# Expert rows on one core: the rows for the dots run 48 rather than 32 rows ahead of the rows for the sums

## The chip, the core and the metric

The kernel runs on one core of a Trainium2 chip. The metric is device time in microseconds (us). The core has five engines that run their own instruction lists in order and meet only at semaphores: TensorE (PE, matmuls), VectorE (DVE), ScalarE (ACT), GpSimd (POOL, which here issues the gathers) and SyncE (SP, which issues the other loads).

## What is computed

The reference is a chain of two transformer blocks on 256 tokens of width 1024. The change touches only the expert layer at its end, `peer`. For each token, 8 heads pick 16 of 16384 experts each, so 128 experts per token; each expert has a row of 1024 numbers in `peer_u` and one in `peer_v`:

```python
def one_block(args):
    xt, et, gt = args          # 128 tokens, their 128 experts each, the gates
    u = expert_u[et]
    v = expert_v[et]
    act = jax.nn.gelu(jnp.einsum('tnd,td->tn', u, xt)) * gt
    return jnp.einsum('tn,tnd->td', act, v)
```

So for every chosen expert one row of `u` is fetched and multiplied with the token (a dot), the dot goes through gelu and is multiplied with the gate (a weight), and then one row of `v` is fetched and added to the token's result with that weight (a sum). The result is added to `x`, and a small gated embedding follows.

## The kernel before

The 256 tokens are two tiles of 128 (t = 0, 1). A "row" here is one gather of 128x1024 numbers (512 KB): for one tile and one of the 128 choices n, the row of each of the 128 tokens. There are 256 rows for dots (dot row r = 128 t + n, kind 0) and 256 rows for sums (sum row r, kind 1). They are handled in 8 steps q of 32 rows: step q has the dot rows 32q to 32q+31, that is two heads of one tile.

The order of the gathers is the table GATHERS, and GpSimd issues them in that order (L499 to L512). Before the change it is: dot rows 0 to 31; then pairs, dot row r followed by sum row r-32; then the sum rows 224 to 255 alone. The gather at place g of the table goes to buffer g % 16 (GBUF = 16), and waits until the gather 16 places earlier has been used: a dot row when VectorE has taken its dot (semaphore row_read), a sum row when TensorE has added it (row_summed). The first gather of a step waits also for the chosen experts (eidx_ready).

VectorE (L2264 to L2284) takes the dots in order (expert_dot, L2199). Between them, before the dots 0, 8 and 16 of step q, it runs the three parts of choose(q+1), which pick the experts of the next step. After the 32 dots of step q it runs expert_weights(q) (L2213): this waits for the semaphore gelu, which ScalarE raises, and makes the weights.

ScalarE (L854 to L863) does for each q: gate_exp(q+1), which loads the table for exp; expert_gelu(q) (L806), which loads the table for gelu and waits for the 32 dots of step q; and spread(q) (L812), which makes for each sum row of the step a 128x128 diagonal matrix with its weights:

```python
for n in range(s * SLICE, (s + 1) * SLICE):
    if not by_pe((1, t, n)):
        continue
    k = SUMMED[PLACE[1, t, n]] - 1
    if k >= DIAGS:
        act.wait_ge(sem("row_summed"), k - DIAGS + 1)
```

There are DIAGS = 8 such matrices (cB), used in turn, so the matrix of sum row k is made only after TensorE has added sum row k-8. The last one of spread(q), for row 32q+31, waits for sum row 32q+23, and ScalarE comes to expert_gelu(q+1) after that.

TensorE adds a sum row with sum_row (L1401): matmuls of the diagonal with the row into M (L1408). Before sum row 128 it waits for x_ready (L1443): VectorE must have added tile 0's result M to x (peer_done(0), L2233), and ScalarE does embed_square(0) before it starts spread(4). The embedding of tile 0 (embed_proj, embed_turn, embed_gate on TensorE, embed_norm, embed_turned, embed_add on VectorE, embed_sigmoid on ScalarE) is set between the rows at places written out by hand. At the end, where only sum rows are left, VectorE adds every second one itself (expert_sum, L2202) and TensorE the others; by_pe says which.

Of the kernel before, what the change touches and what calls it, by code (L numbers as in the profile page):

```python
# [14 lines left out]
TT = TOK // P  # L15
# [13 lines left out]
NSEL = H * PK  # L29
# [11 lines left out]
SLICE = HEADS * PK  # L41
SLICES = H // HEADS
STEPS = TT * SLICES
# [67 lines left out]
def signal(name, i):  # L111
# [5 lines left out]
    if name in SPLIT:  # L117
# [2 lines left out]
    return f"raw_free{h % RING}", h // RING + 1  # L120


GATHERS = [(kind, q // SLICES, q % SLICES * SLICE + n) for step in range(STEPS + 1) for n in range(SLICE)
           for kind, q in ((0, step), (1, step - 1)) if 0 <= q < STEPS]
PLACE = {row: g for g, row in enumerate(GATHERS)}


def by_pe(row):

    kind, t, n = row  # L130
    return kind == 1 and not (t == TT - 1 and n >= NSEL - SLICE and n % 2 == 0)


READ = [sum(not by_pe(row) for row in GATHERS[:g + 1]) for g in range(len(GATHERS))]
SUMMED = [sum(by_pe(row) for row in GATHERS[:g + 1]) for g in range(len(GATHERS))]


def row_used(row):

    g = PLACE[row]  # L140
    return ("row_summed", SUMMED[g]) if by_pe(row) else ("row_read", READ[g])
# [30 lines left out]
def build(nc, A, out):  # L172
    with ExitStack() as ctx:
        sems = {}

        def sem(name):
            if name not in sems:
                sems[name] = ctx.enter_context(nc.semaphore(name))
            return sems[name]
# [254 lines left out]
        def _(pool):  # L434
            def load(dst, src, name):
                pool.dma_start(dst, src).then_inc(sem(name), 16)  # L436
# [61 lines left out]
            load(wproj, A["w_ple_proj"], "l_proj")  # L498
            for g, row in enumerate(GATHERS):  # L499
                kind, t, n = row  # L500
# [4 lines left out]
                if g >= GBUF:  # L505
                    what, count = row_used(GATHERS[g - GBUF])
                    pool.wait_ge(sem(what), count)
# [954 lines left out]
        def _(dve):  # L1462
# [589 lines left out]
            for g in range(2):  # L2052
                n = TURN0["conv_tok"] + g
# [25 lines left out]
            for nb in range(2):  # L2079
                n = slice(nb * 512, (nb + 1) * 512)  # L2080
# [87 lines left out]
            def choose(q, part):  # L2168

                t, s = divmod(q, SLICES)  # L2170
                h = slice(s * HEADS, (s + 1) * HEADS)
                if part == 0:
                    dve.wait_ge(m_free, SPARE0["psc"] + q + 1)
                    key_top(t, 2 * HEADS * s, 2 * HEADS)
                elif part == 1:
                    pairs(HEADS * s, HEADS)
                    pair_top(HEADS * s, HEADS)
                else:
                    places(HEADS * s, HEADS)
                    sub_key(0, HEADS * s, HEADS)  # L2180
                    sub_key(1, HEADS * s, HEADS)
                    V.scalar_tensor_tensor(out=eidx[:, t, s * SLICE:(s + 1) * SLICE],
                                           in0=i12[:, 0, h, :].rearrange("p h k -> p (h k)"), scalar=float(NKEYS),
                                           in1=i12[:, 1, h, :].rearrange("p h k -> p (h k)"),
                                           op0=ALU.mult, op1=ALU.add).then_inc(sem("eidx_ready"), 1)
                    link(V.tensor_copy(gmax[:, h], topv[:, h, 0]))
                    V.tensor_tensor(topv[:, h, :], topv[:, h, :], bcast(gmax[:, h], 2, PK),
                                    ALU.subtract).then_inc(sem("topv"), 1)

            def row_in(row):  # L2190

                g = PLACE[row]
                dve.wait_ge(sem(f"row{g % GBUF}"), 16 * (g // GBUF + 1))
                return rowbufs[g % GBUF]

            def expert_dot(t, n):

                row = row_in((0, t, n))
                V.scalar_tensor_tensor(out=row, in0=row, scalar=1.0, in1=G[:, t, :, :], op0=ALU.mult, op1=ALU.mult,  # L2199
                                       accum_out=dots[:, t, n:n + 1]).then_inc(sem("row_read"), 1)  # L2200

            def expert_sum(t, n):  # L2202

                row = row_in((1, t, n))
                if n == NSEL - SLICE:
                    ins = V.tensor_scalar(T[:, :, :], row, actv[:, t, n:n + 1], None, ALU.mult)
                else:
                    dve.wait_ge(sem("row_read"), READ[PLACE[1, t, n - 2]])
                    ins = V.scalar_tensor_tensor(out=T[:, :, :], in0=row, scalar=actv[:, t, n:n + 1], in1=T[:, :, :],
                                                 op0=ALU.mult, op1=ALU.add)  # L2210
                ins.then_inc(sem("row_read"), 1)

            def expert_weights(q):  # L2213

                t, s = divmod(q, SLICES)
                h, n = slice(s * HEADS, (s + 1) * HEADS), slice(s * SLICE, (s + 1) * SLICE)
                dve.wait_ge(sem("gate_exp"), q + 1)
                link(V.tensor_reduce(gsum[:, h], topv[:, h, :], AX_X, ALU.add))
                link(V.reciprocal(grec[:, h], gsum[:, h]))
                link(V.tensor_tensor(gateT[:, t, n].rearrange("p (h k) -> p h k", h=HEADS), topv[:, h, :],  # L2220
                                     bcast(grec[:, h], 2, PK), ALU.mult))
                dve.wait_ge(sem("gelu"), q + 1)
                V.tensor_tensor(actv[:, t, n], actv[:, t, n], gateT[:, t, n], ALU.mult).then_inc(sem("weighted"), 1)
                dve.wait_ge(sem("weighted"), q + 1)

            def peer_done(t):

                x = xs[:, t, :].rearrange("p (a n) -> p a n", a=2)
                if t == TT - 1:
                    dve.wait_ge(sem("row_read"), READ[-1])  # L2230
                    link(V.tensor_tensor(x, x, T[:, :, :], ALU.add))
                dve.wait_ge(sem("row_summed"), SUMMED[PLACE[1, t, NSEL - 1]])
                V.tensor_tensor(x, x, M[:, :, :], ALU.add).then_inc(sem("x_ready"), 1)  # L2233

            def embed_norm(t):
                dve.wait_ge(sem("norm_std"), 7 + t)
                V.reciprocal(rstd[:, t:t + 1], std[:, t:t + 1]).then_inc(sem("norm_rstd"), 1)

            def embed_turned(t):

                dve.wait_ge(sem("x_turned"), t + 1)
                src = (T[:, :, :], G[:, 1, :, :])[t]
                for g in range(2):
                    c = slice(4 * g, 4 * g + 4)
                    ins = V.tensor_tensor(hT[:, c, t * P:(t + 1) * P], src[:, g, :].rearrange("p (c n) -> p c n", c=4),
                                          bcast(ncols[:, 6, c], 2, P), ALU.mult)
                ins.then_inc(sem("x_cols"), 1)

            def embed_add(t):
                dve.wait_ge(sem("proj_done"), t + 1)  # L2250
                for nb in range(2):
                    n = slice(nb * 512, (nb + 1) * 512)
                    dve.wait_ge(sem("ple_sig"), 2 * t + nb + 1)
                    V.tensor_tensor(sig[:, t, n], G[:, 0, nb, :], sig[:, t, n], ALU.mult).then_inc(sem("proj_read"), 1)
                    dve.wait_ge(sem("proj_read"), 2 * t + nb + 1)
                    V.tensor_tensor(xs[:, t, n], xs[:, t, n], sig[:, t, n], ALU.add).then_inc(sem("out_done"), 1)
# [7 lines left out]
            for q in range(STEPS):  # L2264
                t, s = divmod(q, SLICES)
                for n in range(SLICE):
                    if n in (0, 8, 16) and q + 1 < STEPS:
                        choose(q + 1, n // 8)
                    if (q, n) == (5, 4):
                        peer_done(0)  # L2270
                    elif (q, n) == (5, 12):
                        embed_norm(0)
                    elif (q, n) == (5, 20):
                        embed_turned(0)
                    elif (q, n) == (7, 4):
                        embed_add(0)
                    expert_dot(t, s * SLICE + n)
                expert_weights(q)
            for n in range(NSEL - SLICE, NSEL, 2):
                expert_sum(TT - 1, n)  # L2280
            peer_done(1)
            embed_turned(1)
# [80 lines left out]
```

## Time and profile before

| | |
|---|---|
| median of 3 runs | 1802.79 us (1793.71 to 1805.16) |
| profiled execution, own time | 1804.62 us |
| its span, first to last instruction | 1802.8 us |
| busy: PE, DVE, ACT, POOL | 1564.2, 1063.0, 512.1, 505.2 us |
| first gather issued, last gather issued | 1093.80, 1767.32 us from the span's start |

The expert rows take the time from 1093.80 us to shortly before the end; the last gather is followed by its transfer, its sum and the embedding of tile 1. The time around the span is 1804.62 - 1802.8 = 1.8 us.

### The profile page before, as it was taken

The numbers are of one execution on the slowest core, as the hardware profiler recorded it, in microseconds if no ns is written. First come the engines' busy times: TensorE is split into PE (matmuls) and PEld (weight loads), VectorE is DVE, ScalarE is ACT, GpSimd is POOL, SyncE is SP. The second block draws the span as 40 slices with busy tenths as digits, with TensorE's granted clock in tenths as the row PEclk, the third lists the DMA queues.
The fourth block names the chain that finished last, engine by engine and source line by source line (L and its number), as shares of the span: only waits on it lengthen the run. The fifth ranks groups of instructions, "written<-read, shape, count | busy, mean of one in ns | idle before, by whom it ended". The sixth has DMA issues, their size and how long they took to land.

```text
span 1802.8 us, 19964 instructions
## 1 busy us (share of the span) xinstructions
PE 1564.2 (87%) x7959; PEld 1110.8 (62%) x7959; DVE 1063.0 (59%) x1835; ACT 512.1 (28%) x683; POOL 505.2 (28%) x555
## 2 busy tenths in 40 slices
PE   4988689999999999998999999397777776987787
PEld 3867589988988799887876669342222223442234
DVE  1453565645457565544596658965666666675453
ACT  2440145433432445433421221122122112212111
POOL 2000000000000000000000005557777776777771
PEclk7998899999999999998999999689999998999999
DMA  9537655556657555554432257989999999999994
GB/s 339 181 141 289 244 214 184 176 196 223 245 178 257 194 216 179 191 190 159 147 107 80 87 193 291 418 340 418 418 417 418 418 419 375 416 418 417 418 418 172
DMA packets 114886, 486.80 MB, mean 270 GB/s; under 512 B 12152, under 2 KB 12320, under 8 KB 98544
## 3 DMA queue, kind: packets, MB, share of 16 engines
q0 software_dynamic: 77200, 282.18, 39.0%
q1 hardware_dynamic: 37600, 203.44, 31.6%
q8 instruction: 58, 0.95, 0.2%
q14 instruction: 28, 0.23, 0.0%
HBM read 484.51 MB, written 1.06 MB: 269 GB/s over the span
## 4 chain that ended last, share of the span: by engine, by line
PE 51%; POOL 17%; DVE 13%; DMA 10%; issue 7%; ACT 2%; SPq 0%; POOLq 0%; DVEq 0%; ACTq 0%
PE G L883 21%; PE G L893 19%; POOL late L509 8%; POOL mod L509 4%; DMA ybuf<-in_peer_u,mod 3%; DMA ring<-in_wpack 3%; POOL arena L509 3%; POOL ybuf L509 2%; PE M L1408 2%; DVE wlo L1496 2%; DMA ybuf<-in_peer_v,mod 1%; PE G L921 1%; PE T L883 1%; PE G L1278 1%; DVE mod L2199 1%
## 5 line engine op out<-in xcount | busy, mean ns | idle before, releaser
L1496 DVE TENSOR_TENSOR wlo<-ring,whi 128x2048 fp32r<-128x2048 f32 x120 | 275.0, 2292 | 285.5 <-ACT whi L531 285.1
L531 ACT ACTIVATE whi<-ring 128x2048 fp32r<-128x2048 f32 x120 | 229.4, 1911 | 342.9 <-PE G L893 181.6
L1408 PE MATMUL M<-late,cB 128*128 128x512 f32 x480 | 231.7, 612 | 44.4 <-DMA late<-in_peer_v,mod 44.4
L2199 DVE SCALAR_TENSOR_TENSOR late<-late,G 128x1024 f32<-128x1024 f32 x128 | 154.4, 1219 | 101.2 <-DMA late<-in_peer_u,mod 101.1
L1408 PEld LDWEIGHTS M<-late,cB 128*128 128x128 f32 x480 | 83.8, 189 | 190.0 <-DMA late<-in_peer_v,mod 119.7
L822 ACT ACTIVATE cB<-consts,mod 128x128 f32<-128x128 f32 x240 | 90.2, 398 | 350.7 <-PE M L1408 347.5
L1408 PE MATMUL M<-mod,cB 128*128 128x512 f32 x240 | 121.3, 634 | 39.9 <-DMA mod<-in_peer_v,mod 25.5
L509 POOL DMA_INDIRECT late<-in_peer_v,mod x128 | 122.6, 958 | 39.4 <-issue 35.4
L509 POOL DMA_INDIRECT late<-in_peer_u,mod x128 | 121.0, 946 | 43.1 <-issue 36.6
L1408 PEld LDWEIGHTS M<-mod,cB 128*128 128x128 f32 x240 | 43.3, 197 | 114.9 <-DMA mod<-in_peer_v,mod 63.6
L883 PE MATMUL G<-hTh,whi 128*128 128x256 f32 x760 | 108.6, 286 | 0.0
L883 PE MATMUL G<-hTl,whi 128*128 128x256 f32 x760 | 108.3, 286 | 0.0
L883 PE MATMUL G<-hTh,wlo 128*128 128x256 f32 x760 | 107.7, 285 | 0.0
L883 PEld LDWEIGHTS G<-hTh,whi 128*128 128x128 f32 x760 | 99.6, 195 | 0.1
L883 PEld LDWEIGHTS G<-hTl,whi 128*128 128x128 f32 x760 | 99.6, 195 | 0.0
L883 PEld LDWEIGHTS G<-hTh,wlo 128*128 128x128 f32 x760 | 99.2, 194 | 0.0
L2199 DVE SCALAR_TENSOR_TENSOR mod<-mod,G 128x1024 f32<-128x1024 f32 x64 | 76.3, 1218 | 31.9 <-DMA mod<-in_peer_u,mod 31.5
L893 PE MATMUL G<-whi,fl 128*128 128x512 f32 x320 | 87.9, 396 | 1.9 <-DVE wlo L1496 1.9
L893 PE MATMUL G<-whi,fh 128*128 128x512 f32 x320 | 88.2, 397 | 0.0
L436 POOL DMA_DIRECT2D arena<-in_norm_g x4 | 2.1, 536 | 297.6 <-DVE arena L1779 156.7
L921 PE MATMUL G<-ring,cB 128*32 128x128 f32 x1024 | 42.8, 338 | 38.7 <-DMA ring<-in_wpack 38.7
L509 POOL DMA_INDIRECT mod<-in_peer_u,mod x64 | 60.1, 939 | 45.4 <-issue 18.0
(385 smaller groups left out, 2534.2 us busy)
## 6 DMA issues: line engine op xcount, KB each, us to landing
ring<-in_wpack SPq DMA_DIRECT2D x192, 1024.0 KB, 5.2
mod<-in_ada_b POOLq DMA_DIRECT2D x4, 512.0 KB, 8.9
arena<-in_norm_g POOLq DMA_DIRECT2D x4, 512.0 KB, 7.8
late<-in_peer_u,mod POOLq DMA_INDIRECT x128, 7.8
late<-in_peer_v,mod POOLq DMA_INDIRECT x128, 7.8
xs<-in_x SPq DMA_DIRECT2D x1, 1024.0 KB, 13.2
arena<-in_wsT POOLq DMA_DIRECT2D x1, 1024.0 KB, 8.1
mod<-in_bs POOLq DMA_DIRECT2D x1, 1024.0 KB, 12.5
```

The source lines that it names most:

```text
L436: pool.dma_start(dst, src).then_inc(sem(name), 16)
L509: nc.gpsimd.indirect_dma_start(out=rowbufs[j].rearrange("p a n -> p (a n)"), out_offset=None, in_=(A["peer_u"], A["peer_v"])[kind], in_off ...
L531: nc.scalar.activation(whi[:, q % 2, :], ring[:, raw % RING, :], ACT.Copy).then_inc(hi_done, 1)
L822: nc.scalar.activation(diags[:, k % DIAGS, :], ident, ACT.Copy, scale=actv[:, t, n:n + 1]).then_inc(sem("diag_made"), 1)
L883: ins = nc.tensor.matmul(dst, lhs(k), rhs(k), start=(first and k == 0), stop=(last and k == DC - 1))
L893: ins = nc.tensor.matmul(dst, lhs(t, k0 + k), w[:, :, k, :], start=(first and n + k == 0), stop=(last and n == 2 and k == 3))
L921: ins = nc.tensor.matmul(dst, cB[:, k, 0:32], w[:, :, k, :, r], start=(k == 0), stop=(k == DC - 1))
L1278: ins = nc.tensor.matmul(G[:, b % 2, t, :], xT[:, k, t * P:(t + 1) * P], w[:, k, :], start=(k == 0), stop=(k == 3))
L1408: ins = nc.tensor.matmul(M[:, nb, :], diags[:, k % DIAGS, :], rowbufs[g % GBUF][:, nb, :], start=(n == 0), stop=(n == NSEL - 1))
L1496: V.tensor_tensor(wlo[:, q % 2, :], ring[:, raw % RING, :], whi[:, q % 2, :].bitcast(F32), ALU.subtract).then_inc(raw_free[raw % RING], 1)
L2199: V.scalar_tensor_tensor(out=row, in0=row, scalar=1.0, in1=G[:, t, :, :], op0=ALU.mult, op1=ALU.mult, accum_out=dots[:, t, n:n + 1]).then_ ...
```

## The change

The table GATHERS is written in another form with a lead of LEAD = 48 rows: dot rows 0 to 47; then pairs, dot row r followed by sum row r-48; then the sum rows 208 to 255 alone, of which VectorE takes every second one (24 instead of 16, from n = TAIL = 80 of tile 1). The number of gathers, of buffers (16) and of diagonals (8) stays. VectorE's steps for tile 0's result are moved 12 or 16 dots later in its list: peer_done(0) from dot row 164 to 176, embed_norm(0) from 172 to 188, embed_turned(0) from 180 to 196, embed_add(0) from 228 to 244. The lists of ScalarE and of TensorE keep their order, apart from the rows that VectorE takes at the end.

```diff
-GATHERS = [(kind, q // SLICES, q % SLICES * SLICE + n) for step in range(STEPS + 1) for n in range(SLICE)
-           for kind, q in ((0, step), (1, step - 1)) if 0 <= q < STEPS]
+LEAD = SLICE + 16
+TAIL = NSEL - LEAD
+GATHERS = [(kind, i // NSEL, i % NSEL) for r in range(TT * NSEL + LEAD) for kind, i in ((0, r), (1, r - LEAD))
+           if 0 <= i < TT * NSEL]
...
-    return kind == 1 and not (t == TT - 1 and n >= NSEL - SLICE and n % 2 == 0)
+    return kind == 1 and not (t == TT - 1 and n >= TAIL and n % 2 == 0)
...
-                if n == NSEL - SLICE:
+                if n == TAIL:
...
-                    if (q, n) == (5, 4):
+                    if (q, n) == (5, 16):
                         peer_done(0)
-                    elif (q, n) == (5, 12):
+                    elif (q, n) == (5, 28):
                         embed_norm(0)
-                    elif (q, n) == (5, 20):
+                    elif (q, n) == (6, 4):
                         embed_turned(0)
-                    elif (q, n) == (7, 4):
+                    elif (q, n) == (7, 20):
                         embed_add(0)
...
-            for n in range(NSEL - SLICE, NSEL, 2):
+            for n in range(TAIL, NSEL, 2):
                 expert_sum(TT - 1, n)
```

GpSimd before, from the first gather of step 1 (dot row 32) on; mod, late, arena and ybuf are the places that hold the 16 row buffers, in_peer_u rows are for dots and in_peer_v rows for sums:

```order
L509 DMA mod<-in_peer_u,mod 128x1024 [waits row_read,eidx_ready]
L509 DMA mod<-in_peer_v,mod 128x1024 [waits row_read]
L509 DMA mod<-in_peer_u,mod 128x1024 [waits row_read]
L509 DMA mod<-in_peer_v,mod 128x1024 [waits row_read]
L509 DMA late<-in_peer_u,mod 128x1024 [waits row_read]
```

And the same place now:

```order
L511 DMA mod<-in_peer_u,mod 128x1024 [waits row_read,eidx_ready]
L511 DMA mod<-in_peer_u,mod 128x1024 [waits row_read] x3
L511 DMA late<-in_peer_u,mod 128x1024 [waits row_read] x8
L511 DMA arena<-in_peer_u,mod 128x1024 [waits row_read] x2
L511 DMA ybuf<-in_peer_u,mod 128x1024 [waits row_read] x2
L511 DMA mod<-in_peer_u,mod 128x1024 [waits row_read]
L511 DMA mod<-in_peer_v,mod 128x1024 [waits row_read]
```

The first sum row moved from behind dot row 32 to behind dot row 48, and every later sum row stands 16 dot rows further back.

VectorE before, around peer_done(0) (L2233) in step 5; L2199 is a dot, L2113 the end of the first part of choose(6), rowN the semaphore of buffer N:

```order
L2113 MAX_INDEX mod<-mod,late 128x8 [waits dve_step] x4
L2199 SCALAR_TENSOR_TENSOR mod<-mod,G 128x1024 [waits row0,dve_step]
L2199 SCALAR_TENSOR_TENSOR mod<-mod,G 128x1024 [waits row2]
L2199 SCALAR_TENSOR_TENSOR late,mod<-late,G 128x1024 [waits row4]
L2199 SCALAR_TENSOR_TENSOR late,mod<-late,G 128x1024 [waits row6]
L2233 TENSOR_TENSOR xs<-xs,M 128x1024 [waits row_summed]
L2199 SCALAR_TENSOR_TENSOR late,mod<-late,G 128x1024 [waits row8]
```

And now (L2235 is peer_done(0), L2201 a dot, L2184 to L2189 the end of the third part of choose(6)):

```order
L2184 SCALAR_TENSOR_TENSOR mod<-mod 128x32 [waits dve_step]
L2188 COPY small<-mod 128x2
L2189 TENSOR_TENSOR mod<-mod,small 128x32 [waits dve_step]
L2235 TENSOR_TENSOR xs<-xs,M 128x1024 [waits row_summed]
L2201 SCALAR_TENSOR_TENSOR mod<-mod,G 128x1024 [waits row0]
L2201 SCALAR_TENSOR_TENSOR mod<-mod,G 128x1024 [waits row2]
L2201 SCALAR_TENSOR_TENSOR late,mod<-late,G 128x1024 [waits row4]
```

It moved from behind four dots of step 5 to behind sixteen, with the third part of choose(6) straight ahead of it.

## Rows read from the trace of the kernel before

**Rows 1.** The page's part 2: GB/s moved in 40 slices of 45.07 us.

```profile
GB/s 339 181 141 289 244 214 184 176 196 223 245 178 257 194 216 179 191 190 159 147 107 80 87 193 291 418 340 418 418 417 418 418 419 375 416 418 417 418 418 172
```

**Rows 2.** Timeline, GpSimd: start, us, line, gather, [idle before <- what ended it].

```profile
1169.85 0.94 POOL L509 DMA_INDIRECT mod<-in_peer_u,mod  x1 [4.51 <-DVE mod L2199]
1182.89 0.94 POOL L509 DMA_INDIRECT mod<-in_peer_v,mod  x1 [12.11 <-PE M L1408]
...
1201.96 0.94 POOL L509 DMA_INDIRECT mod<-in_peer_u,mod  x1 [0.31 <-issue]
...
1239.98 0.93 POOL L509 DMA_INDIRECT ybuf<-in_peer_u,mod  x1 [0.30 <-issue]
1241.22 0.94 POOL L509 DMA_INDIRECT ybuf<-in_peer_v,mod  x1 [0.31 <-issue]
...
1509.73 0.94 POOL L509 DMA_INDIRECT mod<-in_peer_v,mod  x1 [6.43 <-PE M L1408]
...
1767.32 0.94 POOL L509 DMA_INDIRECT ybuf<-in_peer_v,mod  x1 [0.30 <-issue]
```

**Rows 3.** Timeline, ScalarE, same columns: the end of spread(0), and of spread(5).

```profile
1230.15 0.40 ACT L822 ACTIVATE cB<-consts,mod 128x128 f32<-128x128 f32 x1 [3.00 <-PE M L1408]
1230.57 1.28 ACT L804 ACT_TABLE_LOAD   x1
1232.11 1.28 ACT L810 ACT_TABLE_LOAD   x1
1248.15 0.23 ACT L810 ACTIVATE mod<-mod 128x32 f32<-128x32 f32 x1 [14.76 <-DVE ybuf L2199]
...
1638.63 1.26 ACT L837 ACTIVATE arena<-T,small 128x512 f32<-128x512 f32 x2
```

**Rows 4.** The page's part 5: diagonals, busy, mean ns, idle before, what ended it.

```profile
L822 ACT ACTIVATE cB<-consts,mod 128x128 f32<-128x128 f32 x240 | 90.2, 398 | 350.7 <-PE M L1408 347.5
```

**Rows 5.** Timeline, TensorE: sums of rows, four matmul records to a row.

```profile
1228.13 1.98 PE L1408 MATMUL M<-ybuf,cB 128*128 128x512 f32 x4 [1.42 <-DMA ybuf<-in_peer_v,mod]
...
1248.18 1.98 PE L1408 MATMUL M<-ybuf,cB 128*128 128x512 f32 x4 [0.58 <-DMA ybuf<-in_peer_v,mod]
...
1505.82 5.35 PE L1408 MATMUL M<-mod,cB 128*128 128x512 f32 x8 [13.28 <-ACT cB L822]
1511.01 3.60 PE L1408 MATMUL M<-late,cB 128*128 128x512 f32 x8
...
1776.86 1.98 PE L1408 MATMUL M<-ybuf,cB 128*128 128x512 f32 x4 [0.50 <-DMA ybuf<-in_peer_v,mod]
```

**Rows 6.** Timeline, VectorE: dots (L2199), starts of the parts of choose, peer_done(0).

```profile
1168.35 1.22 DVE L2199 SCALAR_TENSOR_TENSOR mod<-mod,G 128x1024 f32<-128x1024 f32 x1
...
1169.49 1.22 DVE L2199 SCALAR_TENSOR_TENSOR mod<-mod,G 128x1024 f32<-128x1024 f32 x1
...
1179.60 0.19 DVE L2131 CAST mod<-mod 128x64 f32<-128x64 uint32 x1
...
1184.36 1.22 DVE L2199 SCALAR_TENSOR_TENSOR mod<-mod,G 128x1024 f32<-128x1024 f32 x1
...
1207.06 0.18 DVE L2137 TENSOR_SCALAR mod<-mod 128x32 uint32<-128x32 uint32 x1
...
1212.68 1.21 DVE L2199 SCALAR_TENSOR_TENSOR mod<-mod,G 128x1024 f32<-128x1024 f32 x1
...
1248.93 0.87 DVE L2111 MAX8 mod<-arena 128x8 f32<-128x128 f32 x4
...
1253.74 1.22 DVE L2199 SCALAR_TENSOR_TENSOR mod<-mod,G 128x1024 f32<-128x1024 f32 x1
...
1501.38 1.22 DVE L2233 TENSOR_TENSOR xs<-xs,M 128x1024 f32<-128x1024 f32 x1
```

**Rows 7.** Windows: stretch, length, busy PE PEld DVE ACT POOL, granted clock, DMA share, GB/s.

```profile
1492.00:1506.00 14.00, 0.72 (x3) 0.21 (x2) 12.01 (x41) 3.34 (x7) 8.55 (x10) 0.63 1.03 418
...
1512.00:1530.00 18.00, 18.00 (x50) 8.39 (x49) 11.49 (x30) 3.21 (x8) 13.16 (x15) 1.00 0.98 377
```

## Prediction, made before the changed kernel was run

> **What bounds the kernel now.** I read the page first for where the time is, then the lists of GpSimd, ScalarE, TensorE and VectorE in order of time, asking at each engine what it waits for. In the page's slices the expert rows (from the 26th slice on) move 416 to 419 GB/s, with two dips, 340 and 375 [rows 1]: the stage is one long run of transfers, and only a dip or a later end can change the time. The list of GpSimd says the same in its own way. A gather follows the last one after 1.24 us (1239.98, 1241.22), with an idle of 0.30 us that nothing ended; 512 gathers at that pace are 635 us. What differs is that pace broken by a buffer that is not free: 12.11 us for a sum at 1182.89, 6.43 us at 1509.73, both ended by TensorE, and 4.51 us at 1169.85 for a dot [rows 2]. So an engine other than GpSimd matters only where it frees a buffer later than 16 gathers (19.8 us) after its issue. That is the measure for everything below.
>
> Next, how late the engines are. ScalarE finishes the last diagonal of spread(0) at 1230.15, loads two tables, and then waits 14.76 us, ended by VectorE's dot, before the gelu of step 1 [rows 3]. That number is the reserve that this change spends: ScalarE reaches the gelu before its dots are there. It reaches it only after the diagonals, and the diagonals wait for TensorE: 347.5 of the 350.7 us that ScalarE is idle ahead of them were ended by a sum [rows 4].
>
> **The change, part 1: the wait that is added.** The last diagonal of step q waits for sum row 32q+23. With a lead of 32 this row is fetched behind dot row 32q+55, eight dots before the end of step q+1; with 48 it is fetched behind dot row 32q+71, eight dots *after* the end. VectorE, at the end of step q+1, waits for the gelu; behind that wait stand choose(q+3) and all later dots, which free the buffers that GpSimd needs. The sum rows come 16 pairs later, 16 x 2.48 = 39.7 us; the reserve is 14.8 us; so VectorE waits some 25 us in the weights of a step, where now it waits for nothing.
>
> What reaches GpSimd is less. I count from the issue of dot row 63 (the last of step 1). Sum row 23 is issued 17 places on, at 17 x 1.24 = 21.1. From issue to the start of its sum takes 6.96 us, as sum row 31 did (1241.22 to 1248.18) [rows 2, 5]: 28.1. From the start of that sum to the last diagonal is 2.02 us (1228.13 to 1230.15) [rows 3, 5]: 30.1. From there until both tables are loaded, 1232.11 + 1.28 - 1230.15 = 3.24 us: 33.3. From the gelu to the first part of the next choose 0.78 us (1248.15 to 1248.93): 34.1. That part takes 4.81 us (1248.93 to 1253.74): 38.9. From the start of the released dot to the issue of the gather that waits for it 1.50 us (1168.35 to 1169.85) [rows 2, 3, 6]: 40.4. This gather, dot row 72, stands 18 places behind dot row 63 and would have gone at 22.3. The stall is **18.1 us**.
>
> Nothing hides it: GpSimd's pace is the stage's pace, and after the stall it cannot go faster than 1.24. It comes at the end of each step whose gelu stands behind a spread and has eight more dot rows after it: steps 1 to 6, six times. In step 6 there is no choose left (4.81 less), but embed_sigmoid(0) stands ahead of the gelu, a table (1.28) and two activations (1.26) [rows 3], 2.54 more: 15.8. Step 7 is free: its spread needs sum row 207, which directly follows the last dot row, and the few us by which VectorE starts its sums late lie within the 19.8 us of the buffers. Sum: 5 x 18.1 + 15.8 = **106.3 us**.
>
> The Trainium skill (ScalarE: Activation LUTs, What ACT_TABLE_LOAD costs) puts a switch of tables at 2.66 us, a load of 1283 ns and a drain of 1380 ns. The trace has the load at 1.28 us and no drain after the first one, since the second load starts 1.54 us after the first with the exp in between [rows 3]; after the second load a drain would be hidden now. By the page's figure, with a drain on the second load alone, the sum would be 6 x 1.38 = 8 us higher, an estimate.
>
> **Part 2: the start.** Up to place 48 of the table nothing changes; there a gather waits for dot row 32 until 1169.85 in both kernels. Then before, the next gather waited for the first sum until 1182.89, and place 64 went at 1201.96 [rows 2]. Now this buffer holds a dot row. Dots 32 to 39 were fetched 9 and more places (11 us) earlier, so they are in memory, and take 1.14 us each (1168.35 to 1169.49), so until 1177.5; the second part of choose(2) takes 4.76 us (1179.60 to 1184.36); dot row 40 starts at 1182.3, and its buffer lets place 56 go at 1183.8, where it could have gone at 1179.8: a stall of 4.0. Eight dots on, at 1191.4, the third part takes 5.62 us (1207.06 to 1212.68) [rows 6]; dot row 48 starts at 1197.0, and place 64 goes at 1198.5 instead of 1193.7, a stall of 4.8. Against 1201.96 the start gains **3.5 us**: more dots ahead means that VectorE's choosing is no longer covered by sum rows.
>
> **Part 3: the crossing to tile 1.** Now 6.43 - 0.30 = 6.1 us are lost, because peer_done(0) stands four dots into step 5 while sum row 128 has long landed [rows 2]. After the change peer_done(0) follows dot row 175 and 5.62 us of choose(6). From its start to TensorE's first sum 4.44 us pass (1501.38 to 1505.82), and the first two sums take 5.35 [rows 5, 6]. From the issue of dot row 175: 7.0 landing, 1.1 dot, 5.6, 4.4, 2.7 = 20.8; the buffer of sum row 128 (3 places on) is asked for at 19 x 1.24 = 23.6. The stall goes: **-6.1 us** (bounds: -6.1 and 0, should the margin of 3 us not hold). The other moved steps of VectorE keep their distance to the sums and cost nothing: embed_turned(0) now comes after a stall, but the sums it would hold back are fetched after the same stall.
>
> **Part 4: the end.** The last sum row takes 9.54 us from issue to sum (1767.32 to 1776.86), against 6.96 for one 45 places after a stall [rows 2, 5]: the queue grows slowly over 200 us. With a stall 96 places before the end it has not grown: **-2.6 us**. The tail of 48 rows shared out keeps its pace: each engine gets every second row as before.
>
> Sum: +106.3 - 3.5 - 6.1 - 2.6 = +94.1. The profiled execution took 1804.6 us, 1.8 above the median; so 1898.7 for it, and **1897 us** for the median.
>
> **Rivals.** (a) *The reserve is not spent: not slower.* If ScalarE comes to the gelu in time in spite of the later sums, only parts 2 and 3 are left: 1802.8 - 3.5 - 6.1 = 1793 us, within what a measurement can tell from no change (1%). The point from which it decides is the lead: each row of lead costs 2.48 us, so VectorE begins to wait at 32 + 14.8 / 2.48 = 38 rows and GpSimd at 48 - 18.1 / 2.48 = 40.7. A lead of 48 lies seven rows beyond. For it speaks only that VectorE waits for no gelu now; against it the 347.5 us [rows 4].
> (b) *TensorE stays slow after each stall.* Each stall leaves TensorE idle some 15 us. After its 13.28 us idle at the crossing the granted clock of the stretch was 0.63, two sums took 5.35 us instead of 3.60, and from 1512 on the clock was 1.00 again [rows 5, 7]: off the path. Were it to stay at the lower of its two levels (1.2 of 2.4 GHz), a row would take about 3.5 us instead of the 2.48 between two sum rows: 32 x 1.0 = 33 us per step, of which the buffers hide 11, and 6 x 22 = 130 us would come on top: 2030 us. The Trainium skill (TensorE: Matmul & The Clock Gate, HAM oscillation) tells of just such a loop, in which every wait for data drops the clock and every piece runs cold; the trace has the drop, but also the quick return, so it gets a small chance.
> (c) *The buffers hide nothing.* If all 25 us pass through six times: 150 - 12 = +138, 1941 us.
>
> **How the numbers follow.** Forecast 0.90, (a) 0.05, (b) 0.03, (c) 0.02. The forecast's own range: the latency in the stall lies between 6.96 and 9.54 or, from a queue just emptied, about 2 less, so -2 to +2.6 six times, -12 to +16; the crossing 0 to +6. That is 1885 to 1919; I give 1882 to 1917. Faster by over 1% is not in any case, since all that the change could regain is the 11.8, 6.1 and 4.2 us of stalls: 0.01. Within 1%: 0.05. Slower: 0.94.
>
> **What will show it.** The line of the weights' last multiplication on VectorE should carry six waits of some 25 us, ended by ScalarE's gelu, where now it has none; GpSimd should stand 18 us ahead of dot rows 72, 104, 136, 168, 200 and a little less ahead of 232, ended by a dot; the slices should show six dips; the 12.11 and 6.43 us should be gone, with two of 4 to 5 us near 1180 and 1194. The prediction is wrong if ScalarE's gelu still waits for VectorE.

## The result and the profile after

The changed kernel took 1893.77 us in the median of 10 runs (1890.18 to 1900.42), the kernel before 1794.96 us in the runs beside it: a ratio of 1.0542, 95% interval 1.0516 to 1.0568, 5.4% slower. The forecast was 1897 us. The profiled execution took 1891.01 us.

The GB/s of the page's 40 slices (47.2 us each) for the changed kernel, to be read beside [rows 1]:

```profile
GB/s 335 162 139 306 223 224 178 185 194 278 179 226 210 224 182 194 183 173 158 112 78 111 165 404 417 382 253 418 258 417 257 418 260 418 262 417 277 418 418 195
```

Where there were two dips there are six deep ones, 253 to 277, in every second slice: one for each of the steps 1 to 6. GpSimd's timeline shows what they are; here are the first gather, the gathers behind an idle of over 4.2 us, and the last gather:

```profile
1084.06 1.01 POOL L511 DMA_INDIRECT mod<-in_peer_u,mod  x1 [16.18 <-DVE mod L2164]
...
1135.65 0.94 POOL L511 DMA_INDIRECT mod<-in_peer_u,mod  x1 [6.12 <-DVE mod L2201]
1159.73 0.94 POOL L511 DMA_INDIRECT mod<-in_peer_u,mod  x1 [4.50 <-DVE mod L2201]
1173.63 0.94 POOL L511 DMA_INDIRECT late<-in_peer_u,mod  x1 [4.26 <-DVE late L2201]
1188.32 0.94 POOL L511 DMA_INDIRECT mod<-in_peer_u,mod  x1 [4.75 <-DVE mod L2201]
1247.09 0.94 POOL L511 DMA_INDIRECT mod<-in_peer_u,mod  x1 [19.31 <-DVE mod L2201]
1345.43 0.94 POOL L511 DMA_INDIRECT mod<-in_peer_u,mod  x1 [18.77 <-DVE mod L2201]
1444.56 0.94 POOL L511 DMA_INDIRECT mod<-in_peer_u,mod  x1 [19.57 <-DVE mod L2201]
1542.68 0.94 POOL L511 DMA_INDIRECT mod<-in_peer_u,mod  x1 [18.56 <-DVE mod L2201]
1640.47 0.94 POOL L511 DMA_INDIRECT mod<-in_peer_u,mod  x1 [18.21 <-DVE mod L2201]
1736.77 0.94 POOL L511 DMA_INDIRECT mod<-in_peer_u,mod  x1 [16.58 <-DVE mod L2201]
1854.84 0.94 POOL L511 DMA_INDIRECT ybuf<-in_peer_v,mod  x1 [0.30 <-issue]
```

Six waits of 16.6 to 19.6 us, each ended by a dot, and the two TensorE waits of [rows 2], 12.11 and 6.43 us, are gone. What holds the dot back is in the list of costly groups: VectorE's last multiplication of the weights (L2225), and the diagonals, whose idle time was 350.7 us in [rows 4]:

```profile
L824 ACT ACTIVATE cB<-consts,mod 128x128 f32<-128x128 f32 x232 | 91.6, 401 | 525.4 <-PE M L1410 525.4
...
L2225 DVE TENSOR_TENSOR mod<-mod 128x32 f32<-128x32 f32 x8 | 1.5, 192 | 158.0 <-ACT mod L812 158.0
```

VectorE now stands 158.0 us, in seven waits, before an instruction of 0.19 us. In the kernel before none of its eight executions (there L2223) stood idle first; the one of step 1:

```profile
1248.67 0.22 DVE L2223 TENSOR_TENSOR mod<-mod 128x32 f32<-128x32 f32 x1
```

One of the six cycles in full, first TensorE's sums around it:

```profile
1234.71 1.98 PE L1410 MATMUL M<-ybuf,cB 128*128 128x512 f32 x4 [0.46 <-DMA ybuf<-in_peer_v,mod]
1253.64 6.16 PE L1410 MATMUL M<-mod,cB 128*128 128x512 f32 x8 [16.95 <-DMA mod<-in_peer_v,mod]
...
1577.30 6.27 PE L1410 MATMUL M<-mod,cB 128*128 128x512 f32 x8 [7.71 <-ACT cB L824]
...
1864.66 1.99 PE L1410 MATMUL M<-ybuf,cB 128*128 128x512 f32 x4 [0.53 <-DMA ybuf<-in_peer_v,mod]
```

then ScalarE, which has the last diagonal of spread(0), the exp and the gelu of step 1 without a pause between them:

```profile
1236.73 0.40 ACT L824 ACTIVATE cB<-consts,mod 128x128 f32<-128x128 f32 x1 [2.04 <-PE M L1410]
1237.15 1.28 ACT L806 ACT_TABLE_LOAD   x1
1238.44 0.23 ACT L806 ACTIVATE mod<-mod 128x32 f32<-128x32 f32 x1
1238.69 1.28 ACT L812 ACT_TABLE_LOAD   x1
1239.99 0.23 ACT L812 ACTIVATE mod<-mod 128x32 f32<-128x32 f32 x1
```

and VectorE:

```profile
1240.32 0.19 DVE L2225 TENSOR_TENSOR mod<-mod 128x32 f32<-128x32 f32 x1 [26.40 <-ACT mod L812]
1240.55 0.87 DVE L2113 MAX8 mod<-arena 128x8 f32<-128x128 f32 x4
...
1245.35 1.22 DVE L2201 SCALAR_TENSOR_TENSOR mod<-mod,G 128x1024 f32<-128x1024 f32 x1
```

The idle of 14.76 us ahead of ScalarE's gelu [rows 3] has become an idle of 26.40 us ahead of VectorE's weights. Sum row 23 starts at 1234.71, the last diagonal 2.02 us later, the gelu 3.26 us after that, the released dot 5.36 us after the gelu, and GpSimd's gather 1.74 us after the dot (1247.09).

Counted from the first gather, the start of the last sum comes at 1864.66 - 1084.06 = 780.6 us, against 1776.86 - 1093.80 = 683.1 before: 97.5 us later. That is all but 1.3 us of the difference of the medians, 98.8. (Ahead of the rows the two profiled executions differ by 9.7 us, which the change doesn't touch; other kernels with the same code there began at 1079.6 to 1094.9 us.)

### The profile page after: what moved, and what is told of

It is laid out like the page before. It is cut to its first block and busy times, and to the rows that moved or that the text cites. A ratio compares the mean times of both kernels' runs of the same rounds, so it can differ in the third digit from the quotient of the medians.

```text
span 1889.2 us, 19900 instructions
## 1 busy us (share of the span) xinstructions
PE 1553.0 (82%) x7927; PEld 1100.0 (58%) x7927; DVE 1068.1 (57%) x1843; ACT 513.4 (27%) x675; POOL 504.1 (27%) x555
## 5 line engine op out<-in xcount | busy, mean ns | idle before, releaser
L1410 PE MATMUL M<-late,cB 128*128 128x512 f32 x464 | 226.4, 615 | 48.3 <-DMA late<-in_peer_v,mod 48.0
L1410 PE MATMUL M<-mod,cB 128*128 128x512 f32 x232 | 127.2, 682 | 118.0 <-DMA mod<-in_peer_v,mod 110.3
L2201 DVE SCALAR_TENSOR_TENSOR late<-late,G 128x1024 f32<-128x1024 f32 x128 | 152.2, 1218 | 61.1 <-DMA late<-in_peer_u,mod 61.0
L885 PEld LDWEIGHTS G<-hTl,whi 128*128 128x128 f32 x760 | 98.8, 193 | 0.0
L2225 DVE TENSOR_TENSOR mod<-mod 128x32 f32<-128x32 f32 x8 | 1.5, 192 | 158.0 <-ACT mod L812 158.0
L2201 DVE SCALAR_TENSOR_TENSOR mod<-mod,G 128x1024 f32<-128x1024 f32 x64 | 75.8, 1217 | 19.6 <-DMA mod<-in_peer_u,mod 19.1
```

Source lines behind the costliest of these rows:

```text
L885: ins = nc.tensor.matmul(dst, lhs(k), rhs(k), start=(first and k == 0), stop=(last and k == DC - 1))
L1410: ins = nc.tensor.matmul(M[:, nb, :], diags[:, k % DIAGS, :], rowbufs[g % GBUF][:, nb, :], start=(n == 0), stop=(n == NSEL - 1))
```

## Experiments

The theory: the loss comes from ScalarE's list. It reaches the gelu of step q+1 only after the last diagonal of step q, which waits for a sum that a lead of 48 puts eight dots behind the end of step q+1. The rivals: (1) VectorE itself is late, because with more dots ahead its choosing is no longer covered by sum rows; (2) the longer tail costs the time. All ratios below are to the kernel before in the same runs (1796 us), with 95% intervals; they rest on all the runs and are not quite the quotient of two medians.

**24 diagonals instead of 8.** The changed kernel, with the same order of rows.

```diff
-DIAGS = 8
+DIAGS = 24
...
-        diags = cB
+        diags = carve(arena, 0, (24, P))
```

> The changed kernel with 24 diagonals instead of 8 (kept in a part of arena that is free by then), nothing else. My theory (ScalarE comes to the gelu of the next step only after the last diagonals of this step, and these wait for sums that a lead of 48 puts behind the step's end): the last diagonal of a step now waits for the sum row 16 rows earlier, which is what a lead of 32 had; the waits of 25 us on VectorE and the six stalls of 17 to 19 us on GpSimd vanish, and only the gains are left: 1795 - 3.5 (start) - 6.1 (crossing), about 1785 us. Rival 1 (VectorE's choosing is no longer covered by sum rows once dots run 48 ahead, so VectorE itself is late): the diagonals matter nothing, the time stays near 1894 us. Rival 2 (the longer tail of 48 sums, 24 of them on VectorE): stays near 1894 us too, with idle GpSimd in the tail.

Measured: 1791.23 us, 0.9961 (0.9933 to 0.9989). No wait of VectorE on the gelu is left in its list, and no stall of 17 us on GpSimd's. What is left is the start (4.27 and 4.76 us, as in the changed kernel) and a remnant at the crossing to tile 1:

```profile
1520.61 0.94 POOL L511 DMA_INDIRECT mod<-in_peer_v,mod  x1 [2.10 <-PE M L1410]
1523.59 0.94 POOL L511 DMA_INDIRECT mod<-in_peer_v,mod  x1 [0.80 <-PE M L1410]
1532.17 0.93 POOL L511 DMA_INDIRECT late<-in_peer_v,mod  x1 [1.45 <-PE M L1410]
```

Every row, lead, tail and part of choose is where it was in the slow kernel, so neither rival can hold: the number of diagonals alone takes away the whole loss. The time is 6 us above the expected 1785. In the profile the stage from first gather to last sum is 8.0 us shorter than before (675.0 against 683.1) instead of 9.6, which accounts for 1.6 of them, and the kernel before was 1.4 us slower in these runs; the rest lies within the interval, some 5 us to either side.

**A lead of 40.** `LEAD = SLICE + 8`, and VectorE's four steps 8 dots earlier than in the changed kernel.

> The changed kernel with a lead of 40 rows (VectorE's steps for tile 0 at the matching places), 8 diagonals. My theory: the sum rows come 8 pairs later than with 32, 19.8 us; ScalarE's reserve is 14.8 us, so VectorE waits some 5 us for each gelu, but GpSimd does not stall, since that begins at a lead of 40.7. The start gains 8.3 us (one stall of 4.0 us instead of 11.8, none at the third part of choose), the crossing up to 6.1: about 1781 us. Rival 1 (loss in proportion to the lead, from VectorE's uncovered choosing): half of the loss, about 1845 us.

Measured: 1785.88 us, 0.9938 (0.9913 to 0.9963). VectorE's list of waits has the gelu with

```profile
DVE mod L2225 <- ACT mod L812: 33.2, 6, 7.7
```

that is 5.1 us in five steps and 7.7 in step 6 (expected 5), and GpSimd stood idle for no more than 1.2 us at any of them: at a lead of 40 the wait is there and costs next to nothing. The time is 5 us above the expected 1781, and far from rival 1's 1845.

**A lead of 44.** `LEAD = SLICE + 12`.

> The same with a lead of 44. My theory: VectorE waits 15 us in six steps, GpSimd stalls 18.1 - 4 x 2.48 = 8.2 us in five steps and 5.9 in the sixth, 47 us; the start gains 8.3, the crossing 6, the end 2.6: about 1825 us. Rival 1 (proportional): three quarters of the loss, about 1870 us.

Measured: 1832.61 us, 1.0209 (1.0149 to 1.0268). The same line, and GpSimd's first stall:

```profile
DVE mod L2225 <- ACT mod L812: 92.3, 6, 17.5
```

```profile
1236.44 0.94 POOL L511 DMA_INDIRECT late<-in_peer_u,mod  x1 [8.52 <-DVE late L2201]
```

Per step VectorE waits 15.4 us (expected 15); GpSimd's six idles are 6.58 to 9.59 us, 50.5 in all, or 48.7 without the usual 0.30 of each (expected 47). So the loss is not in proportion to the lead: it begins between 40 and 44 rows, and from 44 to 48 (109.2 us there) it grows by 2.5 us per row and step.

**The gelu ahead of the last 8 diagonals.** Lead 48 and 8 diagonals, as in the changed kernel; only ScalarE's list is reordered.

```diff
                 for n in range(s * SLICE, (s + 1) * SLICE):
+                    if n == (s + 1) * SLICE - DIAGS and q + 1 < STEPS:
+                        if q + 1 < STEPS - 1:
+                            gate_exp(q + 2)
+                        expert_gelu(q + 1)
                     if not by_pe((1, t, n)):
...
-                if 0 < q < STEPS - 1:
-                    gate_exp(q + 1)
-                if q:
-                    expert_gelu(q)
```

> The changed kernel (lead 48, 8 diagonals) with ScalarE's exp and gelu of the next step put ahead of the last 8 diagonals of this step. My theory: the gelu then waits for sum row 32q+15, which is fetched right behind the last dot row of step q+1; VectorE waits some 5 us instead of 25 and GpSimd not at all (20.5 us after the issue of the last dot row, where 22.3 is free): about 1785 us, with up to 6 x 2 us more should the margin not hold. Rivals 1 and 2: near 1894 us.

Measured: 1792.19 us, 0.9977 (0.9951 to 1.0003). VectorE's waits on the gelu:

```profile
DVE mod L2225 <- ACT mod L812: 32.3, 6, 6.5
```

5.4 us per step, and one stall on GpSimd in all six steps:

```profile
1553.37 0.94 POOL L511 DMA_INDIRECT mod<-in_peer_u,mod  x1 [1.27 <-DVE mod L2201]
```

No buffer, no diagonal and no row moved. The time is 7 us above the expected 1785. In its profile the stage is 6.1 us shorter than before (677.0 us) where I had expected 9.6, so I overrated what the change's other parts bring; the last section has a part of the reason.

**24 diagonals with the lead of 32.** The kernel before with the edit of the first experiment.

> The kernel before (lead 32) with 24 diagonals instead of 8. My theory: with a lead of 32 ScalarE already comes to the gelu 14.8 us before its dots, so more diagonals change nothing: 1796 us, within 0.3%. Rival (the 24 diagonals help by themselves, whatever the lead, and that is why the changed kernel recovered with them): faster by some us.

Measured: 1792.99 us, 1.0004 (0.998 to 1.0029): nothing. More diagonals are no gain by themselves.

**4 diagonals with the lead of 40.** `DIAGS = 4` in the kernel with a lead of 40.

> The kernel with a lead of 40, which ran 1786 us, with 4 diagonals instead of 8. My theory: the last diagonal of a step then waits for sum row 32q+27, fetched behind dot row 32q+67, four dots after the end of step q+1; that is where a lead of 44 with 8 diagonals had it (sum row 32q+23, dot row 32q+67). So VectorE should wait 15 us for each gelu and GpSimd stall about 8 us in each of six steps, as there: about 1830 us. Rival (the lead by itself, through VectorE's choosing or the order of transfers, makes the loss): no change, 1786 us.

Measured: 1828.73 us, 1.0179 (1.0138 to 1.0221). Its gelu line and its first stall:

```profile
DVE mod L2225 <- ACT mod L812: 95.9, 7, 17.8
```

```profile
1243.70 0.94 POOL L511 DMA_INDIRECT late<-in_peer_u,mod  x1 [8.46 <-DVE late L2201]
```

These are nearly the numbers of lead 44 with 8 diagonals (92.3 and 8.52 us); the seventh wait, 2.1 us, is that of step 7. Four rows of lead and four diagonals trade one for one, which is what the theory says and neither rival does.

**24 diagonals with the lead of 40.**

> A lead of 40 with 24 diagonals. My theory: VectorE's waits of some 5 us for the gelu go, but they cost GpSimd little, and the transfers already move 418 GB/s in nearly every slice: within 0.2% of the 1786 us of a lead of 40 alone, some 10 us faster than the kernel before.

Measured: 1784.20 us, 0.9949 (0.992 to 0.9979), against 0.9938 for a lead of 40 alone: the intervals overlap, so no difference is shown. VectorE waits for no gelu any more, and the time doesn't show it. GpSimd's first and last gather, and the last sum:

```profile
1083.79 1.01 POOL L511 DMA_INDIRECT mod<-in_peer_u,mod  x1 [16.18 <-DVE mod L2164]
...
1744.85 0.94 POOL L511 DMA_INDIRECT ybuf<-in_peer_v,mod  x1 [0.30 <-issue]
...
1756.54 1.98 PE L1410 MATMUL M<-ybuf,arena 128*128 128x512 f32 x4 [0.53 <-DMA ybuf<-in_peer_v,mod]
```

The sum starts 11.7 us after the last gather, where it was 9.54 before [rows 2, 5].

**The tail shared out over 32 rows only.** The kernel of the first experiment with `TAIL = NSEL - SLICE`.

> The changed kernel with 24 diagonals, where only the last 32 rather than the last 48 sum rows are shared between VectorE and TensorE. My theory: TensorE then takes 16 rows that land 1.25 us apart at 1.72 us each and falls 8 us behind, which the buffers (19.8 us less 9 for the landing and the sum) still cover, and catches up in the shared part: the same time as with 24 diagonals alone, 1791 us, within 3 us. Rival (the sharing of 48 is what keeps the tail going): GpSimd waits for TensorE in the tail, 8 us or more.

Measured: 1788.07 us, 0.9967 (0.9939 to 0.9996): the same as 0.9961. TensorE does hold GpSimd up in the tail, by four short waits, of which two are:

```profile
1727.99 0.94 POOL L511 DMA_INDIRECT arena<-in_peer_v,mod  x1 [0.78 <-PE M L1410]
...
1740.01 0.94 POOL L511 DMA_INDIRECT late<-in_peer_v,mod  x1 [1.44 <-PE M L1410]
```

3.8 us of idle in all, less 1.2 of the usual. In the profile the stage is 676.1 us long, against 675.0 with 48 rows shared; the intervals of the times are too wide for such a difference. Either tail runs without the loss, so rival 2 is out.

## Why the prediction was right

**The added wait (predicted 25 us on VectorE, measured 25.1 to 27.7).** The mechanism was the forecast's: seven waits, ended by the gelu, of which the one of step 7 never reaches GpSimd, as said. Step 6 has the longest, for embed_sigmoid(0). The waits of steps 4, 6 and 7:

```profile
1536.14 0.19 DVE L2225 TENSOR_TENSOR mod<-mod 128x32 f32<-128x32 f32 x1 [25.13 <-ACT mod L812]
...
1735.04 0.19 DVE L2225 TENSOR_TENSOR mod<-mod 128x32 f32<-128x32 f32 x1 [27.69 <-ACT mod L812]
...
1807.20 0.19 DVE L2225 TENSOR_TENSOR mod<-mod 128x32 f32<-128x32 f32 x1 [2.91 <-ACT mod L812]
```

**The stall (predicted 18.1 us five times and 15.8 once, 106.3 in all; measured 109.2).** Less the usual 0.30 the idles are 19.0, 18.5, 19.3, 18.3, 17.9 and 16.3 us. Part of the 2.9 us is the first cycle's last link: from the dot to the released gather 1.74 us passed where I had taken 1.50. A drain after the second table load, worked out at 8 us in all as an alternative, did not come: the gelu starts 1.30 us after that load (1238.69 to 1239.99).

**The start (predicted -3.5, measured -3.9).** Place 64 of the table goes 1188.32 - 1084.06 = 104.3 us after the first gather, against 1201.96 - 1093.80 = 108.2. The two new stalls, 4.26 and 4.75 less 0.30, are the predicted 4.0 and 4.8 within 0.4.

**The crossing (predicted -6.1, measured -6.1 in the changed kernel).** No wait for TensorE is left there. The first sum of tile 1 (1577.30, above) starts 17.2 us after the issue of dot row 175 (predicted 18.1) and the first two take 6.27 us (5.35).

```profile
1560.07 0.94 POOL L511 DMA_INDIRECT ybuf<-in_peer_u,mod  x1 [0.30 <-DVE late L2201]
```

The margin of 3 us was as thin as it looked: with 24 diagonals three small waits come back.

**The end (predicted -2.6, measured +0.3).** This step was wrong. From the issue of the last gather to its sum 9.82 us passed (1854.84 to 1864.66), no less than before, though the last stall was only 95 places away. I had read the growth of this latency as slow and even; it isn't. Within four dot rows, from row 243 to row 247, it went from 7.11 to 8.41 us:

```profile
1764.11 0.93 POOL L511 DMA_INDIRECT late<-in_peer_u,mod  x1 [0.30 <-issue]
...
1774.05 0.94 POOL L511 DMA_INDIRECT ybuf<-in_peer_u,mod  x1 [0.30 <-issue]
```

```profile
1771.22 1.22 DVE L2201 SCALAR_TENSOR_TENSOR late<-late,G 128x1024 f32<-128x1024 f32 x1 [1.21 <-DMA late<-in_peer_u,mod]
...
1782.46 1.22 DVE L2201 SCALAR_TENSOR_TENSOR ybuf<-ybuf,G 128x1024 f32<-128x1024 f32 x1 [1.98 <-DMA ybuf<-in_peer_u,mod]
```

Between these two rows' landings SyncE starts to store the finished result of tile 0, as soon as embed_add(0) has made its first half:

```profile
1773.81 1.67 SPq L431 DMA_DIRECT2D out<-xs  x2
```

These are two stores of 256 KB; 512 KB at 418 GB/s take 1.25 us, and the latency grew by 1.30. The jump moves with embed_add(0), which stands ahead of dot row 244 here: in the kernel before it stands ahead of 228, and the jump lies between dot rows 227 and 231 (7.40 to 8.67 us, stores from 1666.77 on); with a lead of 40 and 24 diagonals it stands ahead of 236, and the jump lies between 235 and 239 (10.48 to 11.76, stores from 1656.75 on). So the 9.54 us held the stores and the 6.96 did not, and since the stores come after the last stall, the stall couldn't take that part back. The rest of the 9.82 us was not followed up.

**The total (predicted +94.1, measured +97.5 in the stage).** The measured terms add up to 109.2 - 3.9 - 6.1 + 0.3 = +99.5; where the other 2 us lie is open. That the time came out within 3 us of 1897 is in part luck: the forecast started from 1802.8, 7.8 us above the median of the kernel before in the runs beside the changed one, and its increase was 4.7 us below the 98.8 between the medians. The range, too, was given as 1882 to 1917 where its own terms make 1885 to 1919, without a reason.

**The rivals.** (a) was out, and its points of decision fit the runs: at 40 rows VectorE waits 5.1 us, as two rows beyond 38 would make it, and GpSimd hardly waits; at 44 GpSimd does. (c) was out: 25.8 us of wait in a step cost GpSimd 18.2. (b) was out too. The windows of one cycle, with their granted clock in the third column from the right:

```profile
1240.00:1252.00 12.00, 0.00 (x0) 0.00 (x0) 11.61 (x44) 0.22 (x1) 3.75 (x4) 0.55 0.23 70
1252.00:1258.00 6.00, 4.36 (x5) 1.67 (x6) 5.93 (x19) 0.40 (x1) 4.70 (x5) 0.50 0.93 335
1262.00:1320.00 58.00, 45.62 (x92) 15.58 (x92) 31.89 (x59) 9.13 (x24) 43.97 (x47) 1.00 1.03 418
```

After 16.95 us idle TensorE does run at the lower level, 0.50, and its first two sums take 6.16 us instead of 3.60; from 1262 on the clock is whole again, long before the next step's diagonals ask for a sum.

## What to carry to other kernels

When a producer is moved further ahead of a consumer, look for every engine whose list holds a step of both: here ScalarE served the sums of one step (through a ring of 8 diagonals) before the gelu of the next, and the ring, not the gather buffers, set how far the lead could go. The reserve can be read before the change: the idle time ahead of the first instruction that serves the *next* group (14.76 us), divided by what a row costs (2.48 us), gave a limit of 38 rows for the wait; the chain followed on to GpSimd gave 41 for the loss, and the runs put the loss between 40 and 44. Reordering that one list, or lengthening that one ring, undid the loss; a lead of 40, short of the point where the loss begins, was 0.6% faster than the kernel before (0.5% with 24 diagonals). The lead of 48 with 24 diagonals, 0.4% faster, can't be told apart from it.

## What was not expected of the hardware

Two limits lie within about 1% of each other in this stage: GpSimd issues a 512 KB gather every 1.24 us, and at the 418 GB/s of the full slices it takes 512 KB / 418 GB/s = 1.25 us to move. A stall that is taken from GpSimd can therefore come back in part as a longer way from issue to sum, and the profiles fit this: 11.7 us at the end of the kernel with a lead of 40 and 24 diagonals, 9.54 before. Its last gather is issued 661.1 us after its first (1083.79 to 1744.85), 12.5 us sooner than before, and its last sum starts 672.8 us after the first gather, 10.3 us sooner. How much of the 2.2 us that is, isn't shown: the kernel before with 24 diagonals kept the stalls of 12 and 6 us, and its last sum came 10.59 us after its last gather.

One jump of this latency, of 1.3 us, goes with the store of tile 0's result (above). Another stays open: with a lead of 40 and 24 diagonals the way from issue to dot went from 9.25 us for dot row 225 to 10.23 for dot row 226, with no store near it.
